# A mixer and mixture-of-experts layer: order of the first parameter fetches, and finer refills of the first expert buffers

### Which function is being tuned?

```python
def reference(x, ...):                       # x: (1, 256, 1024)
    h = rms_norm(x, norm_mix)
    x = x + token_mixer(h, w_in, gdn_conv, ml_conv, ...)
    h = rms_norm(x, norm_ffn)
    x = x + moe_ffn(h, w_router, b_router, w_gate_up, b_gate_up, w_down, b_down)
    return rms_norm(x, norm_final)

def token_mixer(h, w_in, ...):
    proj = h @ w_in                          # heads, gates, and 16 scalar columns (a, b, i, f)
    qkv = silu(causal_depthwise_conv(...))   # 4 taps for each channel: gdn_conv, ml_conv
    ...                                      # gated delta rule, mLSTM, merge, output projection

def moe_ffn(h, ...):                         # 256 tokens, top 4 of 32 experts
    top_val, top_idx = lax.top_k(h @ w_router + b_router, 4)
    gates = softmax(top_val)
    ...
    gu = xb @ w_gate_up[e] + b_gate_up[e]    # 1024 x 2048 for each expert
    act = min(gate, 7) * sigmoid(1.702 * gate) * (clip(up, -7, 7) + 1)
    y = act @ w_down[e] + b_down[e]          # 1024 x 1024 for each expert
```

### What does the change do?

Four things change. ScalarE's queue fetches prm ahead of wsc, and SyncE holds the third piece of w_in, and so all later ones, until wsc has landed. The routing sums follow the second double of the first expert, not the first. The four refills that come first (the remaining row of AHEAD and three doubles) are issued by rows of 1 MB, the first row of a place when TensorE is through with that row (`row_done`), the second at `double_done`; the first expert's first double is worked in the order row 1, row 0. Three semaphores of the routing become one that counts to three.

```diff
--- before.py
+++ after.py
@@ -315,9 +315,12 @@
 
             return doubles[i][0] == GU and i >= DOUBLES + SINGLY
 
+        BY_ROW = range(DOUBLES, DOUBLES + 4)
         for i, d in enumerate(doubles):
             s = ring_order[i] if i < DOUBLES else place_at[released[i - DOUBLES]]
             place_at[d] = s
+            if i in BY_ROW and d != AHEAD:
+                turns[s] += 1
             assert s % 2 == i % 2 and (i % 2 == 0 or s == place_at[doubles[i - 1]] + 1)
             if whole(i) and i % 2 == 1:
                 s -= 1
@@ -432,12 +435,13 @@
                 return STAND_IN + 1 + col
 
             def fetch_row(d, row, dst, e, signal):
-                sp.dma_start(by_block(dst, 1), rows_of(GU, e, d[2])[:, :, row * PIECE:(row + 1) * PIECE]).then_inc(sem(signal), 16)
+                sp.dma_start(by_block(dst, 1), rows_of(d[0], e, d[2])[:, :, row * PIECE:(row + 1) * PIECE]).then_inc(sem(signal), 16)
 
             def fetch_ahead():
                 fetch_row(FIRST, 1, double(FIRST)[:, PIECE:2 * PIECE], fixed(FIRST[1]), "first_full")
                 fetch_row(AHEAD, 0, double(AHEAD)[:, 0:PIECE], fixed(AHEAD[1]), full(place_at[AHEAD])[0])
 
+            sp.wait_ge(sem("scal_loaded"), 32)
             for j in range(2, MOE_FIRST):
                 if j >= RING:
                     sp.wait_ge(sem("piece_done"), j - RING + 1)
@@ -478,12 +482,17 @@
                     if len(expert) == FIXED:
                         sp.wait_ge(sem("items_ready"), 1)
                     expert[col] = sp.value_load(ids[0:1, col:col + 1], min_val=0, max_val=E - 1)
-                if not whole(i):
+                if doubles[i] == AHEAD:
+                    sp.wait_ge(sem("row_done"), 1)
+                    fetch_row(AHEAD, 1, double(AHEAD)[:, PIECE:2 * PIECE], expert[col], full(place_at[AHEAD])[0])
+                elif i in BY_ROW:
+                    for row, done in enumerate(("row_done", "double_done")):
+                        sp.wait_ge(sem(done), i - DOUBLES + 1)
+                        fetch_row(doubles[i], row, double(doubles[i])[:, row * PIECE:(row + 1) * PIECE], expert[col],
+                                  full(place_at[doubles[i]])[0])
+                elif not whole(i):
                     sp.wait_ge(sem("double_done"), i - DOUBLES + 1)
-                    if doubles[i] == AHEAD:
-                        fetch_row(AHEAD, 1, double(AHEAD)[:, PIECE:2 * PIECE], expert[col], full(place_at[AHEAD])[0])
-                    else:
-                        fetch(i, expert[col])
+                    fetch(i, expert[col])
                 elif i % 2 == 0:
                     sp.wait_ge(sem("double_done"), i - DOUBLES + 2)
                     fetch_two(i, expert[col])
@@ -971,7 +980,7 @@
                     mm = pe.matmul(B[0][0:E, S:S + 1], chosen[:, t, :], ones[:, 0:1], start=(t == 0), stop=(t == T - 1))
                 for t in range(T):
                     mm = pe.matmul(B[0][:, S + 32:S + 32 + E], ones[:, :], chosen[:, t, :], start=(t == 0), stop=(t == T - 1))
-                mm.then_inc(sem("counts_done"), 1)
+                mm.then_inc(sem("routing_sums"), 1)
 
             def gate_up(n, e):
 
@@ -988,14 +997,16 @@
                         pe.wait_ge(sem("xT_ready"), i // 2 + 1)
                     d = (GU, col, i)
                     here(pe, d)
-                    for k in (2 * i, 2 * i + 1):
+                    for k in ((1, 0) if d == FIRST else (2 * i, 2 * i + 1)):
                         w = ahead if d == FIRST and k == 0 else double(d)
                         mm = gate_up_row(k, xT_lone[:, k, :] if n == N_GROUPS else xT[:, k, e * SLOTS:(e + 1) * SLOTS], w)
+                        if release_of[d] < len(BY_ROW) and k == (1 if d == FIRST else 2 * i):
+                            mm.then_inc(sem("row_done"), 1)
                     if not keeps:
                         mm.then_inc(sem("double_done"), 1)
                     elif i == KC // 2 - 1:
                         mm.then_inc(sem("shared_first_done"), 1)
-                    if n == 0 and e == 0 and i == 0:
+                    if n == 0 and e == 0 and i == 1:
                         count_items()
                     if n == 0 and e == 1 and i == 2:
                         gather(1, 0)
@@ -1104,7 +1115,7 @@
 
             pe.wait_ge(sem("again_ready"), 1)
             pe.matmul(B[0][0:E, S + 8:S + 8 + MORE], striu[0:E, 0:E], again[:, :], start=True, stop=True)
-            pe.matmul(B[0][:, S + 16:S + 16 + MORE], ones[0:E, :], again[:, :], start=True, stop=True).then_inc(sem("order_done"), 1)
+            pe.matmul(B[0][:, S + 16:S + 16 + MORE], ones[0:E, :], again[:, :], start=True, stop=True).then_inc(sem("routing_sums"), 1)
             pe.wait_ge(sem("onehot_ready"), 4 * T)
             gather(1, 1)
             gate_up(0, 1)
@@ -1118,7 +1129,7 @@
                           start=True, stop=False)
                 pe.matmul(B[0][:, 64 + t * EXTRA:64 + (t + 1) * EXTRA], ones[0:E, :], shift[:, :], start=False, stop=True)
             pe.matmul(B[0][:, 96:96 + EXTRA], ecol[0:E, :].to_broadcast([E, P]), placed[:, :], start=True,
-                      stop=True).then_inc(sem("extra_done"), 1)
+                      stop=True).then_inc(sem("routing_sums"), 1)
             turn_act(0, 0, 2)
             turn_weighted(0, 1)
             open_gate_up(1, 0)
@@ -1798,7 +1809,7 @@
             link(dve.tensor_copy(gatex[:, :, FIXED:E], gates[:, :, 0:E - FIXED]))
             make_weighted(0)
 
-            dve.wait_ge(sem("counts_done"), 1)
+            dve.wait_ge(sem("routing_sums"), 1)
             link(dve.tensor_copy(gatesT, B[0][:, 0:S]))
             link(dve.tensor_copy(rankT, B[1][0:E, 0:S]))
             link(dve.tensor_copy(cntc[:, :], B[0][0:E, S:S + 1]))
@@ -1821,7 +1832,7 @@
                                           in1=expert_at[:, 0:E], op0=ALU.mult, op1=ALU.add))
             link(dve.tensor_copy(expert_at[:, HEAVY:HEAVY + 1], heavy[:, :]))
             glu(0, 0)
-            dve.wait_ge(sem("order_done"), 1)
+            dve.wait_ge(sem("routing_sums"), 2)
             link(dve.tensor_copy(order[:, :], B[0][0:E, S + 8:S + 8 + MORE]))
             link(dve.tensor_copy(totals[:, :], B[0][:, S + 16:S + 16 + MORE]))
             for r in range(MORE):
@@ -1846,7 +1857,7 @@
             glu(0, 1)
             take_xT(1, 1, 3)
             take_xT(1, 0, 4)
-            dve.wait_ge(sem("extra_done"), 1)
+            dve.wait_ge(sem("routing_sums"), 3)
             x3 = lambda at: B[0][:, at:at + T * EXTRA].rearrange("p (t k) -> p t k", t=T)
             dve.tensor_copy(gatex[:, :, LEFT:XCOLS], x3(32))
             dve.tensor_copy(posx[:, :, LEFT:XCOLS], x3(64))
@@ -1938,14 +1949,14 @@
             se.wait_ge(sem("root_warm"), 1)
             se.activation(rstd[:, :], rstd[:, :], ACT.Sqrt).then_inc(sem("root_warm"), 1)
 
-            se.dma_start(wsc[:, :, 0:2 * H], w_in_v[:, :, c_ga:c_ga + 2 * H]).then_inc(sem("scal_loaded"), 16)
-            se.dma_start(wsc[:, :, 2 * H:4 * H], w_in_v[:, :, c_mi:c_mi + 2 * H]).then_inc(sem("scal_loaded"), 16)
             at = 0
             for src, name in ((gdn_conv, "l w (c p) -> (l w c) p"), (ml_conv, "l w (c p) -> (l w c) p"),
                               (norm_mix, "l (c p) -> (l c) p"), (norm_ffn, "l (c p) -> (l c) p")):
                 v = src.rearrange(name, p=P)
                 se.dma_start(prm[at:at + v.shape[0], :], v).then_inc(sem("prm_loaded"), 16)
                 at += v.shape[0]
+            se.dma_start(wsc[:, :, 0:2 * H], w_in_v[:, :, c_ga:c_ga + 2 * H]).then_inc(sem("scal_loaded"), 16)
+            se.dma_start(wsc[:, :, 2 * H:4 * H], w_in_v[:, :, c_mi:c_mi + 2 * H]).then_inc(sem("scal_loaded"), 16)
             def squares(t):
                 se.activation(hn[:, t, :], xs[:, t, :], ACT.Square, accum_out=ss[:, t:t + 1]).then_inc(sem("x_squared"), 1)
 
```

### What does the profiler show before the change?

How to read it: one execution, slowest core, us unless ns; L and a number is a source line. 1 busy time by engine, 2 the same in 40 slices (tenths; PEclk the granted TensorE clock), 3 DMA queues, 4 the chain that set the end, 5 groups by cost and what they waited for, 6 DMA issues and landing times.

```text
span 1197.2 us, 13278 instructions
## 1 busy us (share of the span) xinstructions
PE 1139.7 (95%) x5663; PEld 576.5 (48%) x5663; DVE 309.7 (26%) x737; ACT 128.9 (11%) x218; POOL 14.2 (1%) x39
## 2 busy tenths in 40 slices
PE   8999999999999999998999999999999798989897
PEld 7888888955434344342434343434434242425232
DVE  2679641445302122020202020212202020202021
ACT  3641110001000000000000000000000000000012
POOL 1000100000000000000000000000000000000000
PEclk9999999999999999999999999999999999999999
DMA  9834833659999999999999999999999999999994
GB/s 276 263 116 140 298 115 132 245 247 350 426 428 435 424 435 425 434 425 435 424 434 428 433 425 429 435 426 434 425 433 426 433 426 432 428 434 426 435 417 203
DMA packets 55819, 443.99 MB, mean 371 GB/s; under 512 B 7556, under 2 KB 32368, under 8 KB 36944
## 3 DMA queue, kind: packets, MB, share of 16 engines
q1 hardware_dynamic: 50480, 438.32, 88.5%
q10 hardware_dynamic: 4448, 2.43, 0.9%
q0 software_dynamic: 832, 2.37, 0.6%
HBM read 441.66 MB, written 1.45 MB: 370 GB/s over the span
## 4 chain that ended last, share of the span: by engine, by line
PE 63%; DMA 30%; SPq 2%; DVE 2%; ACTq 1%; ACT 1%; issue 1%; DVEq 0%
PE bank L956 26%; DMA ring<-in_w_gate_up 24%; PE bank L610 13%; PE bank L1021 7%; DMA ring<-in_w_down 6%; PE bank L924 4%; PE bank L1060 3%; PE bank L871 2%; SPq L494 2%; PE bank L839 1%; PE bank L828 1%; PE bank L948 1%; DVE cvg L1675 1%; PE bank L626 1%; PE bank L1045 1%
## 5 line engine op out<-in xcount | busy, mean ns | idle before, releaser
L956 PE MATMUL bank<-ring,cvg 128*64 128x512 f32 x2040 | 452.7, 600 | 27.7 <-DMA ring<-in_w_gate_up 27.3
L956 PEld LDWEIGHTS bank<-ring,cvg 128*64 128x64 f32 x2040 | 145.3, 138 | 315.9 <-issue 273.1
L1021 PE MATMUL bank<-ring,cvg 128*64 128x512 f32 x1024 | 227.9, 600 | 12.8 <-DMA ring<-in_w_down 12.8
L1685 DVE TENSOR_SCALAR cvm<-bank 128x512 f32<-128x512 f32 x33 | 22.8, 692 | 641.9 <-PE bank L956 641.9
L610 PE MATMUL bank<-ring 128*128 128x256 f32 x768 | 170.1, 380 | 0.6 <-DVE ring L1271 0.4
L610 PEld LDWEIGHTS bank<-ring 128*128 128x128 f32 x768 | 144.3, 190 | 20.9 <-issue 1.4
L1021 PEld LDWEIGHTS bank<-ring,cvg 128*64 128x64 f32 x1024 | 76.1, 138 | 161.3 <-issue 161.1
L2090 ACT ACTIVATE cvm<-cvm 128x512 f32<-128x512 f32 x33 | 20.8, 630 | 523.3 <-DVE cvm L1685 523.3
L924 PEld LDWEIGHTS bank<-ltm,hn 128*128 128x128 f32 x480 | 55.9, 192 | 7.5 <-issue 7.5
L1060 PE MATMUL bank<-vb,ltm 128*128 128x512 f32 x128 | 57.9, 594 | 0.0
L924 PE MATMUL bank<-ltm,hn 128*128 128x128 f32 x480 | 56.4, 275 | 0.0
(11 more groups left out here) (356 smaller groups left out, 553.0 us busy)
## 6 DMA issues: line engine op xcount, KB each, us to landing
ring<-in_w_gate_up SPq DMA_DIRECT2D x55, 4096.0 KB, 35.0
ring<-in_w_down SPq DMA_DIRECT2D x58, 2048.0 KB, 35.3
ring<-in_w_gate_up SPq DMA_DIRECT2D x16, 2048.0 KB, 12.2
ring<-in_w_in SPq DMA_DIRECT2D x24, 1024.0 KB, 6.4
ring<-in_w_down SPq DMA_DIRECT2D x12, 1024.0 KB, 34.2
ring<-in_w_out SPq DMA_DIRECT2D x4, 1024.0 KB, 5.0
ring<-in_w_gate_up SPq DMA_DIRECT2D x3, 1024.0 KB, 8.4
ring<-in_w_up_ml SPq DMA_DIRECT2D x2, 1024.0 KB, 5.2
```

The source lines that it names most:

```text
L956: mm = pe.matmul(B[4 + half][side * SLOTS:(side + 1) * SLOTS, :], rows, w[:, (k % 2) * PIECE + at:(k % 2) * PIECE + at + HALF], start=Fals ...
L1021: mm = pe.matmul(B[6 + half][e * SLOTS:(e + 1) * SLOTS, :], actT[:, e, at:at + SLOTS], by_block(double(of[e]), 4)[:, j, half * HALF:(half ...
L1685: dve.tensor_scalar(g2, both[:, :, :, 0], SWIGLU_LIMIT, None, ALU.min).then_inc(sem("glu_g_ready"), 1)
```

### What were the times without the change?

| what | value |
|---|---|
| time, median of 3 runs | 1200.03 us (1199.71 to 1200.21) |
| the profiled execution's own time | 1198.97 us |
| its span | 1197.2 us |
| PE busy | 1139.7 us (95%) |
| DVE busy, ACT busy | 309.7 us, 128.9 us |
| moved by DMA | 443.99 MB, mean 371 GB/s |
| idle before L956 (gate-up products), put to DMA | 27.3 us |
| idle before L1021 (down products), put to DMA | 12.8 us |
| chain that ended last | PE 63%, DMA 30% |

### What happened to the run time?

New time over old: 0.9958, so close to no change.

The changed kernel takes 1195.32 us (median; 1194.72 to 1196.27), the kernel before 1200.12 us in the same comparison. The ratio is 0.9958, with a 95% interval of 0.9945 to 0.9970: 3.6 to 6.6 us faster. The profiled execution took 1195.37 us, its span 1193.6 us.

The account below looks back on a forecast made before the run. Up to about 282 us TensorE was taken to bound the kernel, then the weight transfers. Start 2.4 us plus first refills 2.5 us gave 4.9 us and 1195.1 us, within 1193.2 to 1197.8.

Parts of the forecast that it names:

- the start: Before the projections: with prm first, TensorE's 2.44 us wait vanishes, projections start up to 3 us earlier; taken at 2.4 us.
- the later counts: Expert part: they delay VectorE by 3.6 us against some 2.6 us slack, costing TensorE a few tenths at most.
- The sum, 4.9 us: 2.4 us for the start plus 2.5 us for the first refills, all ahead of the stream that sets the end.
- ScalarE's own issues: At the start, later parameter issues last until 21.97 us; if they don't move up, the third projection doesn't either.
- pieces landing late, so that TensorE waits: First projections: held pieces and scalar columns land late, TensorE waits by 8 us, time 1203 us; slower given 0.04.
- The first four refills issued row by row: First refills: the first comes 1.8 us earlier, next rows at about 288.2 and 290.0 us; taken at 2.5 us.
- the hole: Between 287 and 293 us transfers reach only 261 and 265 GB/s, not 430; 1.0 MB, or 2.3 us, is lost.
- the weight stream sets the end: From the first refills to the end, weight transfers at 430 GB/s bound the kernel, even with weights in store.

### Why the prediction held in its sum, and where its terms were off

The main cause of the gain is the start. With the parameters fetched ahead of the scalar columns and the third weight piece held until both had landed, and the expert part left as before, the kernel took 1196.08 us against 1200.09 us, a ratio of 0.9965 (0.9952 to 0.9979): some 4.2 us of the 5.0 us by the ratios. The refills and the later counts alone took 1199.08 us, a ratio of 0.9992 (0.9981 to 1.0003): some 1.0 us, which cannot be told from nothing.

- **The sum, 4.9 us, and the time, 1195.1 us.** Measured were 4.8 us between the medians and 1195.32 us. But the two terms, 2.4 us for the start and 2.5 us for the refills, were both off, and their errors cancelled: that the sum came out was luck.
- **The start, taken at 2.4 us: too small.** The mechanism was as forecast: with the norm weights and taps (the parameters) fetched first, TensorE turned them at 8.83 us instead of 11.49 us, without a wait, and the third projection, the third long run of projection matmuls, began at 29.24 instead of 32.00 us. The traces of the two kernels give 2.75 us. What the forecast did not have is that the wait for the parameters sometimes costs more than itself. In the two other traces with the old order of the fetches (the refills alone changed, and the hold alone kept) TensorE was idle for 3.4 to 3.9 us ahead of the parameters, its granted clock then fell to one half (the level of 1.2 GHz) for some 3 us, and it began the third projection at 33.10 and 33.26 us. Against these the start is worth 3.9 to 4.0 us. The traced execution of the kernel before took 1198.97 us, about 1.1 us less than the median; that the untraced ones had such falls is likely from their times, and not shown.
- **The reserve on that term, ScalarE's own issues, was well placed.** The forecast said that if ScalarE's later issues did not move up, the third projection would not either. In the traces of the kernel before, of the changed one and of the changed one without the hold, the third projection begins 10.03 us after ScalarE's first table load behind these issues. They moved up in full only with the third weight piece held until the scalar columns had landed. With the hold taken out, ScalarE issued until 20.7 us instead of 19.2 us, TensorE waited 1.98 us for the convolution and ran the third projection at half clock in 8.72 instead of 7.14 us, and the kernel took 1199.24 us. The hold was treated in the forecast as a risk (pieces landing late, so that TensorE waits); no such wait came, and without the hold 1.8 of the 5.0 us were left, by the ratios. With the hold kept and the old order put back the kernel took 1199.31 us: neither part does it alone.
- **Why the hold helps.** Without it a 128 KB fetch of ScalarE's queue took 16.9 us from issue to landing, with it 10.0 us. The Trainium skill, in "DMA: Bandwidth & Descriptors", section "Queues, rings and completion order", says that each DMA engine takes turns between the queues that have work for it, packet by packet. The trace agrees: small fetches on one queue landed later while the other queue's 1 MB pieces were in flight. That this is what held up ScalarE's issues behind them is argued from these times, not shown.
- **The first four refills issued row by row, taken at 2.5 us: this is the step that failed.** It had two errors. First, most of the hole was to be filled, and only part of it was. The rows were issued when forecast, but 3.4 us lay between the first (282.02 us) and the second (285.46 us), with 1 MB to move. Where the transfers ran at 261, 265 and 344 GB/s over 9 us in the kernel before, they ran at 247, 406 and 421 GB/s in the changed one, counted from the same point of the kernel. The lead, which is what the transfers had moved beyond the kernel before at the same point, was 0.65 MB or 1.5 us at 430 GB/s, not 2.5 us. Second, a lead in a stream of transfers lasts only while the queue has places to fill. TensorE returns none between the second and the third expert; in the changed kernel its clock stood at 0.50 just there, the next refill was issued 1.2 us later than before, counted from the mixer's last issues, and the transfers fell to 336 and 180 GB/s for 4 us. By 330 us the lead was gone (-0.07 MB). In two kernels with refills by row whose clock stayed at 1.00 there, 0.42 and 0.44 MB of it survived; in a third, whose clock had fallen just ahead of the first refills, the lead was gone by 310 us. The refills with the later counts, alone, brought 1.0 us by the ratios, which cannot be told from nothing.
- **What stays open.** A lead that survived did not show at the end, and why is open. With ten refills by row 0.44 MB were left at 330 us, worth 1.0 us, and 0.33 MB still shortly before the last weights, where the transfers of every trace fall off over some 10 us. The kernel took 1195.42 us, no less than the changed kernel's 1195.32 us. From the mixer's last issues to the end the traces spread over 954.0 to 956.0 us, and not in the order of their leads, so the 0.85 us by which the changed kernel's expert part is shorter cannot be put to the refills either. Why the clock fell near 320 us in two traces and not in the others is open too: TensorE had been busy without a gap in the changed kernel.
- **The later counts, which put the routing sums behind the first expert's second double, cost nothing that shows,** as forecast. VectorE, late by less than a microsecond for the first expert's activation, did not make TensorE wait: the second expert's rows began 2.74 us earlier than before, the whole of the start's lead. They were always changed together with the refills and not measured by themselves.
- **The forecast that the weight stream sets the end** fits what was seen in part. With the start alone changed, its 2.98 us were still there in full at the end of the trace (954.8 us from the mixer's last issues to the end, as before); but a lead of the stream by itself was not, as said above.

### What carries over to other kernels?

At the start of a kernel, look at what the first matmuls and the first activations wait for, and send these small fetches ahead of the rest of their queue; then look at the other queue, since its large pieces slow the small ones, and hold what isn't needed yet: the third weight piece, issued at 7.77 us without the hold, was first read at about 21 us, as estimated from the matmuls ahead of it. A wait of TensorE early on can cost its length and then another 1.1 to 1.6 us at the lower clock, so its price is read from more than one trace. A hole filled in a stream of transfers can be worth its length only if no later hole swallows the lead: go down the stream and find the next place where buffers are not handed back, and look at how the stream runs out, before counting the gain.

### What did the runs show of the hardware that was not expected?

- TensorE's granted clock fell to about one half (1.2 GHz) after waits of 1.98, 3.40 and 3.87 us, for some 3 us each time, and cost 1.1 to 1.6 us (a third projection that began 1.1 and 1.3 us later than in the trace of before, or took 1.58 us longer). After a wait of 2.44 us in the trace of before it stayed at 1.00, and in two traces it fell near 320 us after a stretch in which TensorE was busy throughout. So the length of one wait did not decide it. The Trainium skill, in "TensorE: Matmul & The Clock Gate", Part 1, says that the throttled clock is the engine's default state and that activity releases it; the falls behind the waits agree with that, the one near 320 us is not explained by it here.
- Issuing a DMA is not free for a busy queue: the one issue of a 4 KB parameter took 2.72 us of ScalarE's time with the hold and 3.64 us without, and the activations behind it waited. The first of the four parameter fetches took 2.26 us to issue behind the two fetches of the scalar columns, and 0.38 us ahead of them.
